# Second feed-forward stage: up projection as seven products of quadrants

### What is the reference?

```python
def conv_ffn(h, w_up, conv_w, conv_b, w_down):     # h 1024 x 1024, w_up 1024 x 5632, w_down 2816 x 1024
    u = h @ w_up
    u = lax.conv_general_dilated(u, conv_w..., padding=[(CONV_W - 1, 0)], feature_group_count=c2) + conv_b
    ug, uv = u[..., :D_FF], u[..., D_FF:]
    return (jax.nn.silu(ug) * uv) @ w_down

hn = rms_norm(h, norm_ffn[i]) * (1 + sc_f) + sh_f
h = h + g_f * conv_ffn(hn, f_w_up[i], f_conv_w[i], f_conv_b[i], f_w_down[i])
...
return rms_norm(h, norm_final)
```

### What does the change do?

A tile of the gate and the same tile of the value form one pair (22 pairs). Weights of a pair are four quadrants (two halves of the 1024 input channels by gate and value), activations are four quadrants (two halves of the channels by two halves of the positions), and the pair's up result is made of seven products, M1 to M7, in the order M3, M5, M4, M2, M1, M6, M7. Each product has 4 tiles of 128 channels by 512 positions and three matmuls for each. M6 and M7 go on top of M3 and M4 in PSUM after ScalarE has copied these out, and VectorE joins the rest. GpSimd makes five sums of weight quadrants for each pair and the low parts; ScalarE makes all high parts, of weights and activations. The activations' seven operands (28 high and 28 low tiles of 128 x 512) are made once, at the stage's start. A step is now one pair, the down part of the two pairs before, and one pair. The weights' high and low parts have four slots of 128 x 512. Loops run 4 times two steps, and the rest is unrolled.

```diff
+def step_units(i, q):
+    k, d, n, j = 14 + 18 * q, 14 + 22 * q, 2 + 3 * q, 2 + 2 * q
+    return (Unit(i, k, d, n, j), Unit(i, k + 7, d + 7, n + 1, j - 2), Unit(i, k + 11, d + 15, n + 2, j + 1, 1, True))
...
+    def sums_begin(pool, unit):
+        pool.wait_ge(raw_landed[unit.raw()], LAND0 + unit.landed())
+        pool.tensor_tensor(block(unit, 0, 1), block(unit, 0, 1), block(unit, 1, 1), ALU.subtract).then_inc(w_sum, 1)
+        pool.tensor_tensor(block(unit, 1, 0), block(unit, 1, 0), block(unit, 0, 0), ALU.subtract).then_inc(w_sum, 1)
...
+    def low(pool, unit, t, down=False):
+        src = down_source(unit, t) if down else source(unit, t)
+        s = unit.slot(t)
+        pool.wait_ge(w_hi_done, unit.operand(HI0 + t + 1))
+        pool.tensor_tensor(slot_of(k.w_lo, s), src, slot_of(k.w_hi, s).bitcast(F32), ALU.subtract).then_inc(w_lo_done, 1)
+
+    def up_pool(pool, unit):
+        sums_begin(pool, unit)
+        low(pool, unit, M3)
+        low(pool, unit, M5)
+        sum_rest(pool, unit, 0)
+        sum_rest(pool, unit, 1)
+        low(pool, unit, M4)
+        sum_rest(pool, unit, 2)
+        for t in (M2, M1, M6, M7):
...
+    def product(pe, unit, p, between=None):
+        s = unit.slot(p)
+        hi, lo = slot_of(k.w_hi, s), slot_of(k.w_lo, s)
+        pe.wait_ge(w_lo_done, unit.operand(LO0 + p + 1))
+        for j in range(4):
+            if between:
+                pe.wait_ge(k.nm["lo"], l0 + 4 * p + j + 1)
+            last = passes3(pe, bank(unit, p), hi[:, j, :], lo[:, j, :], x_hi[p][:, j, :], x_lo[p][:, j, :],
+                           j == 0 and p not in (M6, M7), j == 3, p in (M3, M4, M6, M7))
...
+    def up_dve(dve, unit, prev=None):
+        if prev:
+            taps(dve, prev, 1)
+            taps(dve, prev, 0)
+        if prev:
+            gated(dve, prev)
+        join(dve, unit, 0)
+        if prev:
+            g_low(dve, prev)
+        for n in range(1, 6):
+            join(dve, unit, n)
...
+    def high(act, unit, t, down=False):
+        if unit.k + t >= 4:
+            act.wait_ge(done, DONE0 + unit.free(t))
...
+        act.activation(slot_of(k.w_hi, unit.slot(t)), src, ACT.Copy).then_inc(w_hi_done, 1)
...
+    def up_act(act, unit, prev, following, down=False):
+        if prev:
+            linear(act, prev, 1)
+        high(act, unit, 3)
+        if prev:
+            linear(act, prev, 0)
+        high(act, unit, 4)
+        if not prev:
+            take(act, unit, M3)
+        high(act, unit, 5)
+        if prev:
+            silu(act, prev)
+            take(act, unit, M3)
+        high(act, unit, 6)
+        if prev:
+            g_high(act, prev)
+        take(act, unit, M4)
+        high(act, following, 0, down)
+        take(act, unit, M1)
+        high(act, following, 1, down)
+        high(act, following, 2, down)
...
+    def first_dve(dve):
...
+        scaled(dve, 4)
+        x_low(dve, M3, 3)
+        scaled(dve, 5)
+        dve.wait_ge(f["zero"], 2 * layer + 3)
+        added(dve, M5, 0)
...
+        for m in (M6, M7):
+            for j in range(4):
+                x_low(dve, m, j)
+        for n in range(2, 6):
+            join(dve, first[0], n)
```

More of the change, by code:

```diff
@@ L97, in alloc @@
     k.root0 = k.sb("root0", [P, 1])
-    k.sq_acc = k.sb("sq_acc", [P, S])
-    k.sq_half = [k.sb(f"sq_half{i}", [P, HALF]) for i in range(2)]
-    k.nm_small = [k.sb(f"nm_small{i}", [P, 3, TT]) for i in range(5)]
+    k.sq_room = k.sb("sq_room", [P, 2, S])
+    k.sq_acc = k.sq_room[:, 0, :]
+    k.sq_half = [k.sq_room[:, 1, i * HALF:(i + 1) * HALF] for i in range(2)]
+    k.nm_small = [k.sb(f"nm_small{i}", [P, 3, TT]) for i in range(3)]
     k.ps = [stack.enter_context(nc.psum_tensor(f"ps{i}", [P, S], F32)) for i in range(4)]
-    k.w_raw = [k.sb(f"w_raw{i}", [P, KT, P]) for i in range(2)]
+    k.w_room = k.sb("w_room", [P, 2, S])
+    k.w_raw = [k.w_room[:, i, :].rearrange("p (t n) -> p t n", n=P) for i in range(2)]
     k.w_hi = [k.sb(f"w_hi{i}", [P, KT, P], F32R) for i in range(2)]
     k.w_lo = [k.sb(f"w_lo{i}", [P, KT, P], F32R) for i in range(2)]
-    k.w_mu = k.sb("w_mu", [P, KT // 2, P])
+    k.mu_room = ExitStack()
+    k.w_mu = k.mu_room.enter_context(nc.sbuf_tensor("w_mu", [P, KT // 2, P], F32))
     k.last_landed = k.sem("last_landed")
@@ L122, in alloc @@
     k.nm = {n: k.sem("nm_" + n) for n in
-            ("scale", "sq", "acc", "sum", "ms", "root", "rinv", "bcast", "t", "hi", "lo")}
+            ("scale_or_taken", "sq", "acc", "sum", "ms", "root", "rinv", "bcast", "t", "hi", "lo")}
 def mod_col(layer, which, t=0):
@@ L140, in stage_end, with passes3 @@
     return n
[L143 to L147, removed]
+def passes3(pe, out, w_hi, w_lo, x_hi, x_lo, first, last, skip=False):
+    pe.matmul(out, w_hi, x_hi, start=first, stop=False, skip_group_check=skip)
+    pe.matmul(out, w_hi, x_lo, start=False, stop=False, skip_group_check=skip)
+    return pe.matmul(out, w_lo, x_hi, start=False, stop=last, skip_group_check=skip)
 def split_block(k, pool, s, kts, b, hi0):
@@ L205, in stream_loop, with stream_last @@
     return b0
-def stream_last(k, layer, sources, raws, his, los):
+def stream_last(k, layer, sources, raws, his, los, ups_used=None):
     b0, hi0 = k.blocks, k.hi_extra
+    ups_used = ups_used or (k.w_used, b0 - KT + 2)
     def sp_part(sp):
-        sp.wait_ge(k.w_used, b0 - KT + 2)
+        sp.wait_ge(*ups_used)
         for j, source in enumerate(sources):
@@ L219, in pool_part @@
             pool.wait_ge(k.last_landed, 32 * layer + 32)
-            pool.wait_ge(k.w_used, b0 - KT + 2)
+            pool.wait_ge(*ups_used)
             for n in range(2):
@@ L462, in __init__ @@
         k.front = self
-        small = k.nm_small[self.n]
+        small = k.nm_small[self.n % 3]
         self.ms, self.root, self.rinv = small[:, 0, :], small[:, 1, :], small[:, 2, :]
@@ L476, in scale_dve @@
         c = mod_col(self.layer, self.which + 1)
-        dve.tensor_scalar(self.scale, k.mod[:, c:c + KT], 1.0, None, ALU.add).then_inc(nm["scale"], 1)
-        dve.wait_ge(nm["scale"], 2 * self.n + 1)
-        dve.tensor_tensor(self.scale, self.scale, k.pc[:, self.gain:self.gain + KT], ALU.mult).then_inc(nm["scale"], 1)
+        dve.tensor_scalar(self.scale, k.mod[:, c:c + KT], 1.0, None, ALU.add).then_inc(nm["scale_or_taken"], 1)
+        dve.wait_ge(nm["scale_or_taken"], 2 * self.n + 1)
+        dve.tensor_tensor(self.scale, self.scale, k.pc[:, self.gain:self.gain + KT], ALU.mult).then_inc(nm["scale_or_taken"], 1)
     def ms_dve(self, dve, h):
@@ L626, in scaled @@
             if i == 0:
-                dve.wait_ge(nm["scale"], 2 * n + 2)
+                dve.wait_ge(nm["scale_or_taken"], 2 * n + 2)
             if i >= 4:
@@ L699, in ffn_stage @@
         k.ffn = {n: k.sem("ffn_" + n) for n in
-                 ("zero", "u_copy", "u_lin", "tap", "silu", "gated", "g_hi", "g_free", "resid", "last")}
+                 ("zero", "u_copy_or_done", "u_lin", "tap", "silu", "gated", "g_hi", "g_free", "resid", "last")}
+        for n in ("rows0_or_raw0", "rows1_or_raw1", "rows2_or_joined", "rows3_or_xsum", "acc_or_wsum", "mod_ps_or_whi",
+                  "mod_or_wlo"):
+            k.ffn[n] = k.sem("ffn_" + n)
     f = k.ffn
+    if layer:
+        return ffn_seven(k, a, layer)
     with ExitStack() as st:
@@ L716, in ffn_stage @@
         before = 3 * k.stages
[L717 to L720, removed]
+        m_landed = [f[n] for n in ("rows0_or_raw0", "rows1_or_raw1", "rows2_or_joined", "rows3_or_xsum")]
+        m_acc, m_ps, m_done = f["acc_or_wsum"], f["mod_ps_or_whi"], f["mod_or_wlo"]
     with ExitStack() as st:
@@ L947, in act_up @@
                 act.wait_ge(f["g_free"], T + (s + 1))
-                act.activation(u[wi][:, 2:S + 2], k.ps[2 * s + wi][:, :], ACT.Copy).then_inc(f["u_copy"], 1)
+                act.activation(u[wi][:, 2:S + 2], k.ps[2 * s + wi][:, :], ACT.Copy).then_inc(f["u_copy_or_done"], 1)
                 act.activation(c[wi][:, :], k.ps[2 * s + wi][:, :], ACT.Identity, bias=col(bcol + wi * FT, s),
@@ L1076, in ffn_stage, with __init__, operand, done @@
         stage_end(k)
+M3, M5, M4, M2, M1, M6, M7 = range(7)
+class Unit:
+    def __init__(self, i, k, d, n, j, side=0, after_down=False):
+        self.i, self.k, self.d, self.n, self.j, self.side, self.after_down = i, k, d, n, j, side, after_down
+    def operand(self, t):
+        return self.i * 36 + (self.k + t)
+    def done(self, x):
+        return self.i * 44 + (self.d + x)
+    def free(self, t):
+        return self.done((-4 if t < 2 else 0) if self.after_down and t < 4 else t - 3)
+    def pair(self, x=0):
+        return self.i * 4 + (self.j + x)
+    def landed(self):
+        return self.i * 96 + (32 * (self.n // 2) + 32)
+    def slot(self, t):
+        return (self.k + t) % 4
+    def raw(self):
+        return self.n % 2
@@ L3313, in build @@
             rwkv_stage(k, a)
+        k.mu_room.close()
         if "ffn1" in stages:
```

575 lines of the change are left out of this document (added).

### What does the profiler show before the change?

One profiled execution on the slowest core, in us unless ns is written; L12 is line 12 of the kernel. 1 busy time (PEld: TensorE's weight loads), 2 busy tenths in 40 slices (PEclk: granted clock), 3 DMA queues, 4 the chain that ended last, 5 costly groups with the idle time before them and its releaser, 6 DMA issues.

```text
span 3218.1 us, 62928 instructions
## 1 busy us (share of the span) xinstructions
PE 2999.0 (93%) x25852; PEld 2372.5 (74%) x25852; DVE 1686.2 (52%) x2397; ACT 1106.0 (34%) x1733; POOL 1448.7 (45%) x1416
## 2 busy tenths in 40 slices
PE   5989899999999999999999788999889999999998
PEld 5734466777787877777678577888877878877886
DVE  4578787676534445458033155566546444344445
ACT  2267787232111211116333255545423212211124
POOL 1101000345655556565365245556364555556553
PEclk6899999999999999999999989999999999999999
DMA  5400000623222222221533211121031111111112
GB/s 200 130 8 14 1 2 2 222 66 94 78 77 73 70 70 83 81 73 32 183 118 105 93 62 57 58 83 57 25 105 40 46 48 41 41 46 58 48 42 75
DMA packets 226489, 225.81 MB, mean 70 GB/s; under 512 B 16206, under 2 KB 193953, under 8 KB 226273
## 3 DMA queue, kind: packets, MB, share of 16 engines
q1 hardware_dynamic: 213968, 180.42, 18.1%
q10 hardware_dynamic: 12305, 42.25, 3.6%
HBM read 185.15 MB, written 37.22 MB: 69 GB/s over the span
## 4 chain that ended last, share of the span: by engine, by line
PE 35%; issue 21%; POOL 21%; DVE 6%; DMA 5%; ACT 2%; POOLq 1%; SPq 0%; DVEq 0%; ACTq 0%
POOL w_hi L155 10%; POOL w_lo L157 10%; PE ps L145 6%; PE ps L147 6%; PE ps L146 6%; DMA w_raw<-in_f_w_up_dram 2%; PE ps L2903 2%; PE ps L2915 2%; PE ps L1505 1%; DMA w_raw<-in_f_w_down_dram 1%; PE ps L1494 1%; PE ps L1516 1%; PE ps L2828 1%; PE ps L2952 1%; PE ps L2942 1%
## 5 line engine op out<-in xcount | busy, mean ns | idle before, releaser
L155 POOL TENSOR_TENSOR w_hi<-w_raw,ones 128x128 fp32r<-128x128 f32 (+1 forms) x536 | 444.6, 829 | 1059.3 <-PE ps L147 936.4
L965 DVE SCALAR_TENSOR_TENSOR uc<-u,pc,uc 128x1024 f32<-128x1024 f32 x176 | 278.9, 1585 | 608.5 <-ACT uc L949 596.3
L145 PE MATMUL ps<-hn_hi,w_hi 128*128 128x512 f32 x1408 | 555.8, 395 | 26.7 <-POOL w_lo L157 24.8
L157 POOL TENSOR_TENSOR w_lo<-w_raw,w_hi 128x128 fp32r<-128x128 f32 (+1 forms) x536 | 539.1, 1006 | 42.0
L146 PE MATMUL ps<-hn_lo,w_hi 128*128 128x512 f32 x1408 | 551.7, 392 | 0.0
L147 PE MATMUL ps<-hn_hi,w_lo 128*128 128x512 f32 x1408 | 551.0, 391 | 0.0
L948 ACT ACTIVATE u<-ps 128x1024 f32<-128x1024 f32 x88 | 90.4, 1027 | 940.8 <-PE ps L147 938.5
L145 PEld LDWEIGHTS ps<-hn_hi,w_hi 128*128 128x128 f32 x1408 | 266.5, 189 | 93.8 <-POOL w_lo L157 19.3
L147 PEld LDWEIGHTS ps<-hn_hi,w_lo 128*128 128x128 f32 x1408 | 266.6, 189 | 56.2
L146 PEld LDWEIGHTS ps<-hn_lo,w_hi 128*128 128x128 f32 x1408 | 266.7, 189 | 54.2
L145 PE MATMUL ps<-g_hi,w_hi 128*128 128x512 f32 x640 | 254.8, 398 | 10.4 <-POOL w_lo L157 9.5
(11 more groups left out here) (385 smaller groups left out, 5848.9 us busy)
## 6 DMA issues: line engine op xcount, KB each, us to landing
w_raw<-in_f_w_up_dram SPq DMA_DIRECT2D x88, 512.0 KB, 3.9
f_ada_w<-in_ada_w_dram SPq DMA_DIRECT2D x48, 512.0 KB, 4.0
rwkv_scratch<-rp_stage ACTq DMA_DIRECT2D x48, 512.0 KB, 3.0
w_raw<-in_f_w_down_dram SPq DMA_DIRECT2D x160, 128.0 KB, 2.2
rc_raw<-rwkv_scratch SPq DMA_DIRECT2D x32, 512.0 KB, 4.2
d_r<-in_ada_w_dram ACTq DMA_DIRECT2D x24, 512.0 KB, 6.0
ada_w<-in_ada_w_dram SPq DMA_DIRECT2D x16, 512.0 KB, 8.6
xin<-in_x_dram SPq DMA_DIRECT2D x8, 512.0 KB, 7.2
```

Of the source, the lines that this page charges most:

```text
L145: pe.matmul(out, w_hi, x_hi, start=first, stop=False)
L155: pool.tensor_tensor(hi, raw, one, ALU.mult).then_inc(k.w_hi_done, 1)
L157: pool.tensor_tensor(k.w_lo[s][:, tiles, :], raw, hi.bitcast(F32), ALU.subtract).then_inc(k.w_split if n else k.w_half, 1)
L965: dve.scalar_tensor_tensor(out=c[wi][:, :], in0=u[wi][:, tap:tap + S], scalar=k.pc[:, bass.ds(i * (2 * FF_TILES) + col, 1)], in1=c[wi][:, ...
```

### How long did it take before?

| | |
|---|---|
| time, median of 3 | 3217.84 us (3217.58 to 3218.03) |
| profiled execution | 3219.89 us, span 3218.1 us |
| TensorE | 2999.0 us busy (93%) |
| VectorE | 1686.2 us (52%) |
| GpSimd | 1448.7 us (45%) |
| ScalarE | 1106.0 us (34%) |
| first matmul of the second feed-forward stage's up blocks | at 2451.0 us |
| last up matmul on L145 starts | at 3149.5 us |
| TensorE busy in 2500 to 3100 us | 98 to 99 us of each 100, granted clock 1.00 |

### What did the forecast say?

The prediction took TensorE to bound the stage, so that the number of matmuls and any new wait count. Its terms, -60 - 6 + 23 + 8 = -35 us, gave 3183 us, range 3165 to 3206 us, with 0.87 for faster.

### Faster or slower?

Change in run time: -1.6%.

| | before | with the change |
|---|---|---|
| median | 3217.71 us (4 runs, 3217.45 to 3218.03) | 3169.75 us (4 runs, 3158.84 to 3171.08) |
| ratio | | 0.9842, 95% interval 0.9827 to 0.9856 |
| profiled execution, span | 3218.1 us | 3157.1 us |
| first up matmul of the second feed-forward stage to the end of the span | 767.0 us | 717.9 us |

The kernel is 48 us faster. The profiled execution of the changed kernel is the fastest of its four. It reaches the stage at 2439.1 us, where the kernel before reaches it at 2451.0. The instructions ahead of the stage are the same in both; the change only lays some of their buffers out anew. From the first up matmul on, the difference is 49.1 us, close to the 48.0 us between the medians.

A forecast was written before the change was run, and what follows sets the result against it.

The forecast's parts named there:

- 60 us from 264 matmuls: Up part on TensorE: a pair falls from 96 matmuls to 84, over 22 pairs 264 fewer, 60 us saved at 0.2267.
- 6 us from waits for GpSimd that go away: Short TensorE waits before nearly every second block, about 10 us in the whole stage, should mostly go: 6 us saved.
- 23 us for the longer start: Stage's start: VectorE makes 52 operations, about 40 us, TensorE follows them in the first pair and idles about 23 us.
- 8 us for waits in the steady part and the tail: Added waits: 6 us in the steady part, around GpSimd's work and ScalarE's copy of M3, and 2 us for the tail.
- The chain that would have made the kernel slower: Last join through linear, taps, silu, copy, high part to GpSimd late: 3 us per pair, 66 us, about 3250 us; slower 0.09.
- The sum of -35 us: Whole forecast change: -60 matmuls, -6 waits gone, +23 start, +8 new waits and tail, giving 3183 us.

### Why was the prediction right in its direction and where its terms were off?

The main cause of the measured 48 us is TensorE's count of matmuls: 264 fewer of 512 columns at 0.2267 us each, 59.8 us. With one product per pair computed twice, so that the count was nearly that of before, the stage took 769.3 us against 717.9 with the change and 767.0 before, and the kernel 3216.3 us against 3213.5 for the kernel before on the same chip: 252 matmuls brought back 51.4 us in the stage. Two further terms offset each other in part: from the first down part on, TensorE waits 23.3 us less (some 25 us of waits went, 2 came), and the start of the stage costs 34.1 us more. Together that makes 49.1 us in the stage of the profiled executions.

- **"60 us from 264 matmuls": right.** A steady step, which happens to have 264 matmuls too (two pairs' up products and two tiles' down products), takes 59.84 us, which is 264 x 0.2267, and so leaves no wait.
- **"6 us from waits for GpSimd that go away": too small, it was about 25.** Between the first and the last down part the kernel before took 19.7 us more than its matmuls alone, and the end of the stage became 5.7 us shorter with the same number of matmuls. With GpSimd's low parts cut to 8 of 128 columns, the kernel before lost 22.6 us in this stage; a wait of 2.5 us for the last down weights stayed in that run and is gone with the change. The step that failed was to price the waits by the idle time of the matmul groups alone (11.4 us in the stage). A matmul's row is 0.39 us long where the next one starts 0.23 us later, so it covers the first 0.16 us of every wait, and the matmul after the one that waited comes 0.1 us late as well. The sum that shows all of it is the step's own duration, 67.5 us, less 288 matmuls. Whether the move of the high parts to ScalarE or the four slots in place of two buffers ended these waits was not tried apart.
- **"23 us for the longer start": too small, it was 34.** The mechanism was right. VectorE must make the activations' operands, it was busy for 50.2 of the first 51 us, and TensorE followed it. (The prediction's own figures, 40 us of VectorE less 19 us of matmuls, give 21.) The size was off because VectorE's 52 operations were priced at 0.74 to 0.82 us, as they ran before, when GpSimd was nearly idle there (1.1 of 24.2 us). Together they took some 55 us, not 40. The change put 12 sums of activations and its weight work on GpSimd beside them, and the low parts took 1.25 us (12 of them) and 1.69 us (8 of them). With GpSimd's 12 sums cut to 32 columns, these fell to 0.82 and 1.19 us, and the start became 10.7 us shorter, the gap between 34 and 23. TensorE's lower clock is not the cause: extra matmuls raised the granted clock from 0.64 to 0.86 in the worst stretch, the start stayed at 97 us (96 without them), and VectorE's list ended 51.3 us after the first up matmul (51.2 without them). TensorE began its second pair 2.5 us after the end of that list, so a full clock in the first pair could have given back 2.5 us at most.
- **"8 us for waits in the steady part and the tail": there were 2.** The loop steps have none. GpSimd does wait for ScalarE, but its low parts are in time even where two up parts stand side by side. The 2 us lie where three up parts stand in a row, near the end. The chain that would have made the kernel slower, from the join over taps and silu to the next high part, did stretch (taps 1.94 us instead of 1.57) and stayed inside its slack.
- The sum of -35 us was 14 us short of the 49.1 us in the stage: two terms were too cautious (by 19 and 6 us) and one cost was too small (by 11 us). The measured 3169.75 lies inside 3165 to 3206, in part by luck: with the start at the 23 us foreseen, it would have been about 3159 us, outside the range.

What makes the count reach the end time is the move of the high parts. With them back on GpSimd it was busy for 64.7 us of a step of 68.6, and the kernel took 3267 us in its one run.

### What carries over to other kernels?

When a change takes work off the bounding engine, price its new work on the other engines at the rate it will have beside its new neighbours: VectorE's operations with both inputs in SBUF went from 0.82 us to 1.25 and 1.69 us, half again to twice as much, while GpSimd worked beside them. Measure waits by the duration of a whole loop step less the pure time of its matmuls; the idle rows of TensorE showed 11.4 us where 22.6 us came back. An algorithm with fewer products pays here because its sums ride on engines with slack, so check first that the engine that makes the operands can still keep up, and look for the cost at the start, where TensorE has no other work; here it was 34 us.

### What did the runs show of the hardware?

VectorE and GpSimd hold each other up, instruction by instruction. Beside GpSimd's sums, VectorE's subtraction of 128x512 took 1685 ns and GpSimd's own 1727. The same subtraction with 32 columns took 1239 ns beside a GpSimd sum of 1286, where other 32-column operations of the same run took 250 ns. The short ones were not waiting for data from GpSimd: the last two ran beside weight work that they do not use, and took as long. VectorE's operation with one input in PSUM kept 737 ns throughout. Timeline of the run in which VectorE's low parts of the activations have 32 columns, VectorE and then GpSimd:

```profile
2470.15 0.25 DVE L1521 SCALAR_TENSOR_TENSOR x_lo<-x_sum,scl,x_hi 128x32 fp32r<-128x32 f32 x1 [0.63 <-ACT x_hi L1513]
...
2476.30 9.37 DVE L1524 TENSOR_TENSOR x_lo<-x_t,x_hi 128x32 fp32r<-128x32 f32 x8
```

```profile
2476.94 1.27 POOL L1250 TENSOR_TENSOR w_lo<-w_room,w_hi 128x512 fp32r<-128x512 f32 x1
2478.16 5.02 POOL L1278 TENSOR_TENSOR x_t<-x_t 128x512 f32<-128x512 f32 x4
```

The Trainium skill, page "SBUF — State Buffer", section "Who interferes with whom", says that a VectorE instruction with two SBUF inputs contends with a GpSimd instruction that reads SBUF. Its section "SBUF: two separate sides" says that whichever starts first gets the shared ports for the whole instruction and the other fully blocks. By that rule a short instruction waits as long as the other engine's long one; the trace agrees (1239 beside 1286 ns). For two long ones it agrees only in part. VectorE's low part took 0.74 us beside short GpSimd sums, and GpSimd's sum 1.29 us beside short VectorE operations, 2.03 us one after the other, but in turns with each other a pair of them passed every 1.69 us.

The same instructions ahead of the stage led to its first up matmul at 2451.0 us in the kernel before, and at 2447.7 in the run of it with GpSimd's low parts cut to 8 columns; in the changed kernel at 2439.1, and in the five runs made from it at 2441.1 to 2446.4. The granted clock of whole executions goes with part of it: 0.965 in the changed kernel's execution of 3158.84 us, 0.961 to 0.962 in the three of 3169 to 3171 us; but the kernel before has 0.965 too, so the rest stays open. Differences of 10 us in whole executions were no verdict here; the stage's own duration was, and its steady step repeated to 0.01 us.
